# Last mLSTM head's fifth output products ahead of its transposes, other load points, factor rows a head later, six modulation buffers

## What was changed

1. On TensorE, for the last head, `out_raw(4)` is called directly behind `out_raw(3)`, ahead of `turn_back`. So that its bank (AT bank 3) is free, the last head's transposes are put 640 columns apart, not 1024, and lie in banks 0 to 2.
2. SyncE loads the second half of the output weights when the memory's last users have signalled (`exp_ready`, `var_ready` of the last head), no longer after `h_ready`. ScalarE issues the reload of x behind its work on these weights, no longer ahead of its splits of the head's output.
3. GpSimd writes the factor rows behind head 1 and reads them behind head 2 (before: 0 and 1).
4. The first sixteen modulation units go through six buffers, no longer four. The two new ones are `row_mem`, and a mix of `row_mem`, `sqsum` and `diag`.

```diff
--- before.py
+++ after.py
@@ -235,7 +235,10 @@
         early_end = hT[:, 14:16, :].rearrange("p a t -> p (a t)")
         early = ((early_at[:, 0:UNIT],), (early_at[:, UNIT:2 * UNIT],),
                  (early_at[:, 2 * UNIT:2 * UNIT + UNIT // 2], early_end[:, 0:UNIT // 2]),
-                 (xflat[:, vt_n:vt_n + UNIT],))
+                 (xflat[:, vt_n:vt_n + UNIT],),
+                 (row_mem[:, 0:2, :].rearrange("p s m -> p (s m)"),),
+                 (row_mem[:, 2, 0:UNIT // 4], row_mem[:, 2, UNIT // 4:UNIT // 2], sqsum[:, 0:UNIT // 4],
+                  diag[:, 0:4, :].rearrange("p c l -> p (c l)")))
         EARLY = len(early)
 
         PJ = ctx.enter_context(nc.psum_tensor("PJ", [P, 2, 2, 512], F32))
@@ -267,7 +270,7 @@
         start_row, start_turned, start_mod = sem("start_row"), sem("start_turned"), sem("start_mod")
         sums_zero = sem("sums_zero")
         early_full, early_made = [sem("early_full0"), sem("early_full1")], [sem("early_made0"), sem("early_made1")]
-        early_more = [sem("early_more0"), sem("early_more1")]
+        early_more = [sem("early_more0"), sem("early_more1"), sem("early_more2"), sem("early_more3")]
         gates_in, mlc_in = sem("gates_in"), sem("mlc_in")
         h_split, l_split = [sem("h_split0"), sem("h_split1")], [sem("l_split0"), sem("l_split1")]
         uh_ready, ul_ready, acth_ready, ada_row = sem("uh_ready"), sem("ul_ready"), sem("acth_ready"), sem("ada_row")
@@ -325,7 +328,7 @@
 
         GROUP = ((0, PROMPT), (PROMPT, TOK))
         def late_full(n):
-            return n // 2 + 1 - KT // 2
+            return n // 2 + 1 - KT + (2 * KT - 1 - n % 2) // EARLY + 1
 
         FFN = (("up", HALVES[0] // 2, 0), ("down", KT // 2, 0), ("up", HALVES[1] // 2, HALVES[0]),
                ("down", KT // 2, HALVES[0]))
@@ -388,7 +391,7 @@
                 wide = UNIT // len(places)
                 for i, place in enumerate(places):
                     sp.dma_start(place, rows_of[:, i * wide:(i + 1) * wide]
-                                 ).then_inc(early_full[n % EARLY] if n % EARLY < 2 else early_more[n % 2], 16)
+                                 ).then_inc(early_full[n % EARLY] if n % EARLY < 2 else early_more[n % EARLY - 2], 16)
 
             def load_late(n, part, k):
 
@@ -497,9 +500,9 @@
                         splits[s].add(3 * GROUPS[0] + (1, 2)[s])
                         start_up(s)
 
-                    sp.wait_ge(h_ready, A_HEADS)
-                    sp.wait_ge(state_out, 64 * A_HEADS)
-                    for u in range(2):
+                    sp.wait_ge(m_out, 32)
+                    for u, unused in enumerate((exp_ready, var_ready)):
+                        sp.wait_ge(unused, A_HEADS)
                         sp.dma_start(turn[u][:, :].rearrange("p (k m) -> p k m", m=WIDE),
                                      w_out[0][0, u * 4 * P:(u + 1) * 4 * P, WIDE:2 * WIDE].rearrange("(k p) m -> p k m", p=P)
                                      ).then_inc(out0_full[u], 16)
@@ -700,12 +703,12 @@
                                            ).then_inc(m_out, 16)
                     for h in range(A_HEADS):
                         ml_head(h)
-                        if h == 0:
+                        if h == 1:
                             pool.wait_ge(factor_ready, 3)
                             write_rows(0, 0, post_a[:, 0, :, :])
                             write_rows(0, 1, pre_a[:, 1, :, :])
                             write_rows(1, 0, post_a[:, 1, :, :])
-                        if h == 1:
+                        if h == 2:
                             pool.wait_ge(row_out, 96)
                             read_post(0)
                             read_pre(0)
@@ -1126,11 +1129,7 @@
                     ret_group(GROUPS[1] - 1, True)
 
                 a.wait_ge(h_ready, A_HEADS + layer * B_HEADS)
-                if layer == 0:
-                    for c in range(CH):
-                        a.dma_start(x_tok[:, c, :], x_prompt[0] if c == 0 else x_sample[0, (c - 1) * P:c * P, :]
-                                    ).then_inc(x_back, 16)
-                else:
+                if layer == 1:
                     a.dma_start(uT[:, :, :], x_saved_dram).then_inc(x_back, 16)
                 if layer == 0:
                     for k in OUT0_ORDER[2:]:
@@ -1138,6 +1137,9 @@
                     a.wait_ge(state_out, 64 * A_HEADS)
                     for u in range(2):
                         high_out0(u)
+                    for c in range(CH):
+                        a.dma_start(x_tok[:, c, :], x_prompt[0] if c == 0 else x_sample[0, (c - 1) * P:c * P, :]
+                                    ).then_inc(x_back, 16)
                     for c in range(CH):
                         a.wait_ge(run_done, CH + c + 1)
                         square_rows(0, 0, c, FIRST_BANKS[0][c])
@@ -1528,7 +1530,7 @@
 
                 norm_col = [COL_MLN, COL_RETN][layer]
 
-                def head_tail(tile, hh, col, gates, from_psum, split_next, turning=()):
+                def head_tail(tile, hh, col, gates, from_psum, split_next, turning=(), apart=1024):
 
 
                     v.memset(wait_here[:, :], 0.0)
@@ -1553,7 +1555,7 @@
                         ins = v.scalar_tensor_tensor(
                             hT[:, tile + vh, :] if isinstance(tile, int) else
                             hT[:, ds(tile + vh, 1), :].rearrange("p a t -> p (a t)"),
-                            ATf[:, vh * 1024:vh * 1024 + TOK],
+                            ATf[:, vh * apart:vh * apart + TOK],
                             cols[:, col + vh:col + vh + 1] if isinstance(col, int) else cols[:, ds(col + vh, 1)],
                             gt[:, 2 * hh + vh, :], ALU.mult, ALU.mult)
                     ins.then_inc(h_ready, 1)
@@ -1638,7 +1640,8 @@
                             ins = v.bn_stats(stats[:, c, :], hn[:, c, :])
                         link(ins)
                         head_tail(2 * h, hh, norm_col + 2 * h, EVACS_BEFORE_ML + 7 * (h // 2) + 6 + hh, False,
-                                  hh if h < A_HEADS - 2 else None, OUT0_ORDER[0:2] if h == A_HEADS - 1 else ())
+                                  hh if h < A_HEADS - 2 else None, OUT0_ORDER[0:2] if h == A_HEADS - 1 else (),
+                                  TOK if h == A_HEADS - 1 else 1024)
                 else:
                     scnt, dcnt, ocnt, gcount, swn = (Tally() for _ in range(5))
                     scnt.n = A_HEADS
@@ -1927,7 +1930,7 @@
                     if n % EARLY < 2:
                         pe.wait_ge(early_full[n % EARLY], 16 * turns)
                     else:
-                        pe.wait_ge(early_more[n % 2], 16 * len(places) * turns)
+                        pe.wait_ge(early_more[n % EARLY - 2], 16 * len(places) * turns)
                 else:
                     places = ((h_units[:, n % 2, :],) if n < GAP_N else
                               [gap_places[n % 2][:, j, :] for j in range(4)] if n < TURN_N else (turn[n % 2],))
@@ -2178,11 +2181,12 @@
                         ins = pe.transpose(chunks(2)[:, c, :], qk[:, 2 + hh, c * P:(c + 1) * P], ident)
                     ins.then_inc(score_full, 1)
 
-                def turn_back():
+                def turn_back(apart=1024):
                     pe.wait_ge(hn_ready, hnn.add())
                     for vh in range(2):
                         for c in range(CH):
-                            ins = pe.transpose(chunks(2 * vh)[:, c, :], hn[:, c, vh * P:(vh + 1) * P], ident)
+                            at = vh * apart + c * P
+                            ins = pe.transpose(ATf[:, at:at + P], hn[:, c, vh * P:(vh + 1) * P], ident)
                     ins.then_inc(ht_full, 1)
 
                 def out_raw(c):
@@ -2296,8 +2300,10 @@
                                 q_tile(1)
                             else:
                                 out_raw(3)
+                                pe.wait_ge(o_free, CH * A_HEADS - 1)
+                                out_raw(4)
                             if hh == 1:
-                                turn_back()
+                                turn_back(TOK if last else 1024)
                 else:
                     full[0].add()
                     full[1].add()
@@ -2365,8 +2371,6 @@
                     ret_group(True)
 
                 if layer == 0:
-                    pe.wait_ge(h_ready, A_HEADS)
-                    out_raw(4)
                     pe.wait_ge(l_split[1], splits[1].add())
                     for half in range(2):
                         pe.wait_ge(htl_ready, 2 * half + 2)
```

## The computation

```python
def modulation(cond, w, b):
    mod = jax.nn.silu(cond) @ w + b
    return [m[:, None, :] for m in jnp.split(mod, 6, axis=-1)]

def mlstm_mixer(u, w_in, b_gate, g_norm, w_out, C0, n0, m0):
    z = jnp.einsum('btd,de->bte', u, w_in).astype(F32)
    q, k, v, o, gates = jnp.split(z, [hk, 2 * hk, 2 * hk + hv, 2 * hk + 2 * hv], axis=-1)
    ...
    h_f, Cf, nf, mf = mlstm_scan(q, k, v, ig_f, lf_f, C0[:, 0], n0[:, 0], m0[:, 0])
    h_b, Cb, nb, mb = mlstm_scan(flip_t(q), flip_t(k), flip_t(v), flip_t(ig_b), flip_t(lf_b),
                                 C0[:, 1], n0[:, 1], m0[:, 1])
    h = head_norm((h_f + flip_t(h_b)).transpose(0, 2, 1, 3), g_norm)
    h = h.reshape(B, T, hv) * jax.nn.sigmoid(o)
    y = h.astype(u.dtype) @ w_out
    ...

def trunk(x, cond, ...):
    for i in range(DEPTH):
        sh1, sc1, g1, sh2, sc2, g2 = modulation(cond, ada_w[i], ada_b[i])
        u = rmsnorm(x, norm_gain[i, 0]) * (1 + sc1) + sh1
        y = mlstm_mixer(u, ...)      # layer 0; retention_mixer in layer 1
        x = x + g1 * rmsnorm(y, norm_gain[i, 1])
        u = rmsnorm(x, norm_gain[i, 2]) * (1 + sc2) + sh2
        f = conv_ffn(u, ...)
        x = x + g2 * rmsnorm(f, norm_gain[i, 3])
```

## Baseline

| what | value |
| --- | --- |
| time, median of 3 runs | 1920.29 us (1919.26 to 1922.29) |
| the profiled execution, its own time | 1919.13 us |
| its span in the trace | 1917.3 us |
| PE (TensorE) busy | 1869.3 us, 97% |
| DVE (VectorE) busy | 904.8 us, 47% |
| ACT (ScalarE) busy | 623.1 us, 33% |
| POOL (GpSimd) busy | 121.9 us, 6% |
| chain that ended last | PE 87%; DVE 6%; DMA 2%; issue 2%; ACT 2% |
| granted TensorE clock, mean | 0.99 |
| DMA, mean over the span | 106 GB/s |
| 1 MB loads of ml_w_in into a ring slot | median 11.3 us from issue to landing |

### One profiled run, no edit

How to read it: one execution, slowest core, us unless ns; L and a number is a source line. 1 busy time by engine, 2 the same in 40 slices (tenths; PEclk the granted TensorE clock), 3 DMA queues, 4 the chain that set the end, 5 groups by cost and what they waited for, 6 DMA issues and landing times.

```text
span 1917.3 us, 27233 instructions
## 1 busy us (share of the span) xinstructions
PE 1869.3 (97%) x11143; PEld 1673.7 (87%) x11143; DVE 904.8 (47%) x1682; ACT 623.1 (33%) x884; POOL 121.9 (6%) x145
## 2 busy tenths in 40 slices
PE   7998999999999999999999999999999999999998
PEld 5757987589987999988999999998788998899987
DVE  5415526656642565536543343337146654265633
ACT  4323233453321333325322323224135332133312
POOL 3102000010000000012000000000000000000002
PEclk8999999999999999999999999999999999999999
DMA  9844411643343323223232221245631321323221
GB/s 273 291 180 40 159 53 52 221 142 88 109 165 99 88 66 87 68 87 117 72 105 67 88 88 38 87 128 184 211 89 45 86 68 66 88 67 87 66 88 55
DMA packets 191251, 204.09 MB, mean 106 GB/s; under 512 B 8075, under 2 KB 157315, under 8 KB 187459
## 3 DMA queue, kind: packets, MB, share of 16 engines
q1 hardware_dynamic: 178355, 179.55, 30.5%
q0 software_dynamic: 4736, 12.66, 2.5%
q10 hardware_dynamic: 8080, 10.74, 1.7%
HBM read 190.28 MB, written 8.45 MB: 104 GB/s over the span
## 4 chain that ended last, share of the span: by engine, by line
PE 87%; DVE 6%; DMA 2%; issue 2%; ACT 2%; POOL 1%; SPq 0%; DVEq 0%; POOLq 0%
PE PJ L1960 41%; PE AT L1970 12%; PE PJ L1970 9%; PE PJ L2139 9%; PE PJ L2110 2%; PE PJ L2014 2%; PE AT L2014 2%; PE AT L2331 1%; PE AT L1939 1%; PE AT L2347 1%; DVE h_both L1350 1%; DMA ring<-in_ml_w_in 1%; DVE uT L1333 1%; PE AT L2175 1%; PE AT L2344 1%
## 5 line engine op out<-in xcount | busy, mean ns | idle before, releaser
L1960 PE MATMUL PJ<-h_both,w_high 128*128 128x320 f32 x3584 | 674.6, 310 | 0.0
L1960 PEld LDWEIGHTS PJ<-h_both,w_high 128*128 128x128 f32 x3584 | 562.4, 188 | 2.9 <-issue 1.7
L1776 DVE SCALAR_TENSOR_TENSOR sq<-PJ,cols,sq 128x127 f32<-128x127 f32 (+4 forms) x504 | 189.0, 431 | 237.3 <-ACT sq L1180 216.2
L1960 PE MATMUL PJ<-h_both,w_low 128*128 128x320 f32 x1280 | 291.6, 309 | 0.0
L1366 DVE TENSOR_TENSOR w_low<-ring,w_high 128x2048 fp32r<-128x2048 f32 (+1 forms) x64 | 142.1, 2221 | 167.4 <-ACT w_high L834 167.4
L1960 PEld LDWEIGHTS PJ<-h_both,w_low 128*128 128x128 f32 x1280 | 214.1, 188 | 0.0
L834 ACT ACTIVATE w_high<-ring 128x2048 fp32r<-128x2048 f32 (+1 forms) x64 | 118.8, 1856 | 204.9 <-PE PJ L1970 140.0
L2139 PE MATMUL PJ<-w_high,h_both 128*128 128x256 f32 (+1 forms) x672 | 161.2, 331 | 0.0
L1380 DVE TENSOR_TENSOR ring_low<-ring,w_high 128x2048 fp32r<-128x2048 f32 x37 | 84.7, 2288 | 134.9 <-ACT w_high L852 133.9
L1180 ACT ACTIVATE sq<-PJ,cols 128x640 f32<-128x640 f32 x80 | 70.9, 886 | 184.5 <-PE PJ L1960 184.5
L2139 PEld LDWEIGHTS PJ<-w_high,h_both 128*128 128x128 f32 x672 | 115.3, 191 | 16.5 <-issue 5.2
(11 more groups left out here) (325 smaller groups left out, 2658.1 us busy)
## 6 DMA issues: line engine op xcount, KB each, us to landing
ring<-in_ffn_w_up SPq DMA_DIRECT2D x88, 512.0 KB, 5.0
ring<-in_ret_w_in SPq DMA_DIRECT2D x24, 1024.0 KB, 7.8
ring<-in_ffn_w_down SPq DMA_DIRECT2D x40, 512.0 KB, 4.7
hT<-in_ada_w SPq DMA_DIRECT2D x16, 1024.0 KB, 5.9
ring<-in_ml_w_in SPq DMA_DIRECT2D x12, 1024.0 KB, 11.3
xT<-in_ada_w SPq DMA_DIRECT2D x12, 1024.0 KB, 7.2
turn<-in_ada_w SPq DMA_DIRECT2D x8, 1024.0 KB, 5.8
ring<-in_ret_w_out SPq DMA_DIRECT2D x6, 1024.0 KB, 5.2
```

The costliest lines, as they stand in the source:

```text
L1776: ins = v.scalar_tensor_tensor(o, z, scalar, o, ALU.mult, ALU.add)
L1960: ins = pe.matmul(PJ[:, s, b, 0:HALF], w[:, at + k * step:at + k * step + P], x[:, k, b * HALF:(b + 1) * HALF], start=(k == 0 and n == 0), ...
```

## Expected

The prediction took TensorE, busy 97% of the span, to set the end. Its terms, 6 + 3.5 + 2.5 = 12 us, gave 1908.5 us, range 1903 to 1915, with a chance of 0.87 for faster.

## Measured

New time over old: 0.9887, so faster.

| kernel | median | runs | ratio to the kernel before, 95% interval |
| --- | --- | --- | --- |
| before, same session | 1921.29 us (1919.26 to 1922.91) | 4 | 1 |
| changed | 1899.18 us (1898.16 to 1899.91) | 4 | 0.9887 [0.9871, 0.9903] |

What follows compares the result with a forecast made beforehand.

Steps and rivals of the forecast that it cites:

- the three places: Layer 0's last head, row factors and modulation stream, where TensorE stands idle or repeats work slowly; 12 us together.
- Two more buffers give 2.5 us: Modulation stream, layer 0: two more buffers let the queue run ahead; near its rate already, so 2.5 us counted.
- Rows written one head later give 3.5 us: Layer 0, 156 to 190 us: rows written later meet loads with more slack; 3.5 of 4.9 us idle counted.
- The last head gives 6 us: Layer 0's last head: fifth output products at 340.0, split products near 344.8 instead of 351; 6 us.
- The earlier output weights and the reload of x behind them should delay nothing: Layer 0's last head: output weights asked for some 5 us earlier, so the x reload behind them delays nothing.
- The rival, 20 us lost to postponed writes and to the reload of x: Writes hold up four loads by 9 us each, x reload delays modulation loads; 1928 us, chance 0.04 for slower.
- The sum of the terms as independent: Layer 0: 6 + 3.5 + 2.5 = 12 us, all ahead of a chain that runs on TensorE.

## Afterwards

### Why the prediction was wrong

The change made the kernel 1.13% faster (1921.29 to 1899.18 us, ratio 0.9887 [0.9871, 0.9903]), and 12 us had been forecast, to 1908.5 us (1920.29 less 12 is 1908.3). The main cause of the outcome is that three waits of TensorE for transfers or for other engines went away, and with each of them the stretch of half-speed work behind it: the idle time fell by 11.3 us (48.0 to 36.7) and the busy time of the same 11143 matmuls by 8.4 us (1869.3 to 1860.9). In the traces the granted clock (1.00 is TensorE's full 2.4 GHz) tells slow work from fast. The forecast had the three places right, and sized two of them from idle time alone; at those two the gain was 13.9 us, and 6 had been counted.

- **"Two more buffers give 2.5 us": mis-sized, it was 7.5 us.** This is the step that failed most. From 95 to 124 us TensorE was idle 4.0 us at a DMA share of 0.83, and the forecast took this as a queue near its rate and counted 2.5 us of the idle time. The room for more transfers lay ahead: from 55 to 113 us the share was 0.79 (276 GB/s) and rose to 0.92 (339 GB/s) with six buffers, 3.7 MB more in the same 58 us, so that from 113 us on nothing was left to wait for (share 0.01). And 8.77 us on the chain hid more than 4 us of idle time: between the waits short products ran, from 121.65 us on at half speed (1.89 us for eight that took 1.04), and the value products behind them took 6.98 us, where they take 5.94 in the changed kernel. The whole stretch went from 19.57 to 12.08 us, 4.15 us of it idle time and 3.34 us slow work. With four buffers put back it took 19.54 us at a clock of 0.83 again, and the kernel 8.1 us more.

- **"Rows written one head later give 3.5 us": the idle part was right, 3.8 us, the term was 6.4 us.** The wait ahead of the scores of head 1, the second of four, went away (3.82 us), and head 1's stretch behind it went from 24.31 us at a clock of 0.89 to 21.75 us at 1.00, 2.6 us that the forecast left out. That the small writes delay the load is shown: with only the writes and the reads of the rows moved back to one head earlier, a 1 MB weight load took 27.0 us to land and not 14.7, TensorE waited 10.4 us for what hangs on it, and the kernel took 11.1 us more.

- **"The last head gives 6 us": right, 5.5 us.** Here the forecast took slow work in: 6.29 us against 3.60 for the same eight matmuls. The stretch went from 14.19 to 7.95 us, and 0.7 us came back in a wait for the next modulation unit. With the whole last-head part taken back, the load points with it, the kernel took 6.9 us more.

- **"The earlier output weights and the reload of x behind them should delay nothing": nearly right (one new wait of 1.3 us for a modulation unit stands behind them), but the step missed what the load points are for.** The forecast had the weights asked for some 5 us earlier and gave the whole 6 us to the order of TensorE's work. They were asked for at 299.38 and 325.07 us, 32.7 and 7.0 us before VectorE finished the last head (332.03); in the kernel before it was at 344.87, directly behind it. With the new order and the old load points the kernel took 8.4 us more than the changed one: the fifth products in front of the transposes make the head ready later, the loads behind it land later, and TensorE stands 5.1 us and then runs at half speed. So the order alone brought no measurable gain. The new load points without the new order were not run.

- **The rival, 20 us lost to postponed writes and to the reload of x: did not come.** With half of the writes and the reads of the rows in it, the rest of heads 1 to 3 took 93.04 us, before 93.07. The 1 MB load issued just ahead of the first write took 25.0 us to land, and no wait of TensorE shows for it: the loads there have the slack that the forecast claimed.

- **The sum of the terms as independent: not so for the buffers.** With all parts in place the three places do add up (7.5 + 6.4 + 5.5 = 19.4 of the 19.7 us between the spans). But six buffers alone on the kernel before brought 4.6 us [2.1, 7.3] and not 7.5: TensorE came 7.9 us sooner to a load that the row writes held up, and in the profiled execution it waited 14.2 us there and began head 1's scores 2.5 us later than before. Taken back one at a time, the three parts cost 8.1, 11.1 and 6.9 us, 26.1 in all against 21.7 of the whole, an excess that the intervals of the ratios alone leave uncertain. The buffers need the later rows for their full gain; the later rows alone were not run.

What the slow work is was tested by itself. With useless matmuls in TensorE's gaps of the kernel before and every load at its old place in the program, the fifth output products took 3.70 us, not 6.29, and the modulation stretch ran at a clock of 1.00, not 0.83. The total fell by only 2.3 us [0.6, 4.0], because what was won was mostly waited for at the next transfer. So at these two places the low clock is a cost behind idle time and not contention. At head 1 the fillers ended 2.92 us before the wait did, and the clock was 0.93 behind it, so there it rests on the changed kernel, which had no wait and ran at 1.00.

### What to carry to other kernels

- Price a wait of TensorE as the length of the whole stretch up to where the granted clock is 1.00 again, not as its idle time: here 11.3 us of idle time had 8.4 us of slow work behind them. A window whose clock is under 1.00, or the same matmuls at two durations, is the sign.
- Ask of a prefetch where the queue had room before the wait, not how busy it is in the wait; and ask of each gain what the engine meets next. A part may be worth nothing alone (here the order without its load points) or less (the buffers without the later writes: 4.6 us, where their stretch won 7.5).
- Small strided writes are kept away from a load that something waits for: 1 MB landed after 14.7 us without them and after 27.0 us with them, though most of its data passed in about 3 us.

### What the hardware showed that I had not expected

- A load's data and its landing lie far apart under small writes: with the rows written early about 1 MB passed from 158.4 to 161.6 us, and the load counted as landed at 175.3 us, with the DMA engines at a share of 0.74 and 15 GB/s in between. Even without row writes the same load took 14.7 us (148.5 to 163.2 us), with nothing moving after 155 us (two windows of the changed kernel are shown below). What holds it then is not settled here; ScalarE's small state outputs, issued at the same moment, were not taken away in any run.
- The landing hardly followed the issue: issued at 156.4, 154.0 and 148.4 us in three kernels with the rows behind head 0, the load landed at 176.7, 177.0 and 175.3 us, and at 179.2 us in a fourth that issued it at 148.5. So the landing is not a fixed time behind the issue, and the cause of that wasn't found.
- The clock fell behind gaps as short as 1.5 us that followed each other: before the products at 121.65 us TensorE had been idle 0.60, 1.47 and 1.50 us between groups of about 1 us, and they ran at half speed, 1.2 GHz of 2.4. Rows of the kernel before:

```profile
116.59 1.04 PE L1939 MATMUL AT<-hT,silu_c 128*2 128x512 f32 x8 [0.60 <-DMA hT<-in_ada_w]
119.11 1.04 PE L1939 MATMUL AT<-hT,silu_c 128*2 128x512 f32 x8 [1.47 <-DMA hT<-in_ada_w]
121.65 1.89 PE L1939 MATMUL AT<-hT,silu_c 128*2 128x512 f32 x8 [1.50 <-DMA hT<-in_ada_w]
```

The two windows of the changed kernel, from the issue of its load to its landing:

```profile
148.50:155.00 6.50, 5.54 (x23) 4.29 (x24) 6.08 (x17) 1.96 (x2) 0.00 (x0) 1.00 0.64 202
155.00:163.20 8.20, 8.20 (x49) 7.52 (x49) 7.30 (x28) 0.31 (x2) 0.00 (x0) 1.00 0.00 0
```
